# HGRN2 heads: forget-gate tiles first, with the logarithm and the exponentials moved forward

## Chip, cores and metric

The kernel runs on the 8 cores of one Trainium2 chip. Each core computes one of the 8 batch elements on its own; there is no exchange between cores. The time is the device time of the slowest core, in microseconds (us).

## What is computed

The reference is a two-layer backbone. Layer 0 is a bidirectional gated recurrence with 16 heads (HGRN2), layer 1 a bidirectional RG-LRU. The change lies in layer 0 alone. What matters of it:

```
q, v, zf, zb, g = split(h @ w_in, 5)
q = silu(q)
def forget(z):
    f = lb + (1 - lb) * sigmoid(z)
    return log(f), 1 - f
# per head and direction, in chunks of 64 tokens:
b = cumsum(log f)
o = (scores of q*exp(b), k*exp(-b), masked) @ v + (q * exp(b)) @ S
S = exp(b_last) * S + (k * exp(b_last - b))^T @ v
# readout
y = rms(o_forward + o_backward) * silu(g)
```

There are 2304 tokens (256 of context and 2048 of the latent), 16 heads, and 128 key and 128 value channels a head.

## The kernel before

All five engines run programs that are written out by hand, in an order fixed in the code, and meet through counting semaphores: an instruction waits until a counter has reached a number. Nothing reorders the work.

**Software pipeline of the heads.** `pe_heads`, `act_heads`, `dve_heads` and `pool_heads` loop over slots s = -1 to 15. In a slot, the projections of the next head `hp = s + 1` are mixed with the attention part of the head `ha = s`. Slots 0 to 14 have both; slot 15 has no projections.

**Tiles.** The projection of a head is 20 tiles t = 0 to 19. TensorE (PE) multiplies the weights of q, forward gate f, backward gate b or output gate g (i = 0, 1, 2, 3) with a block of tokens from `TBS` (bi = 0 to 3: 512 tokens, bi = 4: 256). Before, tile t has bi = t // 4 and i = t % 4, so the order is q, f, b, g in each block. The tiles alternate between two PSUM banks (`pb[k % 2]`), and `pe_proj` (L704) starts tile t when the counter `a_ev` says that tile t-2 has been evicted. `act_evict` (L1112) on ScalarE (ACT) does that: Silu for q (L1123) and g (L1127), Tanh for f and b (L1132).

**Units.** The gates are worked on in two token units: unit 0 is blocks 0 and 1 (1024 tokens, tiles 0 to 7), unit 1 the rest (1280 tokens). For a unit ScalarE takes a logarithm (`act_ln`, L1153), VectorE (DVE) does four scans over it (`dve_scan`, L1528 to L1541) and four small copies of chunk ends (`dve_ends`, L1551 to L1554, counter `v_ex`), ScalarE takes four exponentials (`act_exp`, L1159 to L1163), and VectorE forms Q and K (`dve_QK`, L1575 and L1584). The logarithm of unit 0 stands behind tile 7 of ScalarE's order, the exponentials of unit 0 behind tile 12; the ones of unit 1 stand behind tile 19. ScalarE's functions lie in table sets, and a compiler puts an ACT_TABLE_LOAD where the set changes.

**Attention part.** `KT_AT = (5, 10, 14, 16, 18)` names the tiles behind which `pe_kt` (transposes of K, L747) and one or two `pe_scores` (L785 to L790) stand; ScalarE copies the transposes (`act_kt`, L1141). `M_AT = (7, 12, 15, 17)` names the tiles behind which two `pe_M` (state products, L764) stand; `dve_states` (L1496, L1500) folds each into the running states, and a later `pe_M` waits for the states of the one two before it. `dve_mask` (L1516) turns scores into masked probabilities; scores q wait for mask q-2. Four or five projections of v (`pe_v`, L732, cast to SBUF by VectorE at L1508) stand behind tiles 9 and 14 and after tile 19, and in slots 0 to 7 a piece of modulation (`pe_wm`, L675) behind tile 17.

**End of a slot.** After tile 19 PE does the last M, the output blocks (L819 to L827) and the sums of squares (L846). ScalarE does the logarithm of unit 1, squares (L1178), reciprocal roots (L1194, L1196), the exponentials of unit 1, and at the very end `act_rates` (L1170), and only then tile 0 of the next slot. VectorE does scans, Q, K and readouts (L1592, L1596).

VectorE's order in a slot before, in the code's own words:

```python
dve_mask(e, ha, 0)
dve_states(e, ha, range(0, 2))
if hp < NH:
    dve_scan(e, hp, 0)
    dve_ends(e, hp, 0)
...
dve_vu(e, vu, 0)
dve_mask(e, ha, 1)
dve_states(e, ha, range(2, 4))
dve_mask(e, ha, 2)
if hp < NH:
    dve_QK(e, hp, 0)
```

## Time and profile before

| what | value |
|---|---|
| time, median of 3 runs | 2216.06 us (2086.45 to 2220.74) |
| the profiled execution, its own time | 2075.58 us |
| span on its slowest core, first to last instruction | 2074.0 us |
| spans of the eight cores | 2063.9 to 2074.0 us |
| mean granted TensorE clock | 0.906 to 0.911 of full |
| PE, DVE, ACT, POOL busy | 79%, 73%, 66%, 19% of the span |

The profiled execution is the one that all rows come from. Slots 0 to 14 of the head stage lie between about 140 and 1119 us of the span. A slot lasts 61.7 to 65.4 us. A timeline row gives the start in us, the duration, the engine, the source line, the operation, what it writes and reads, how many equal instructions are merged in it, and in brackets how long the engine was idle before it and what ended that idle time. A profile may miss single matmul records, so a group of 16 can read x15 and begin one record late.

### The profile page before, as it was taken

How to read it: one execution, taken by the hardware profiler on the slowest of the kernel's cores; microseconds unless marked ns; L12 is line 12 of the kernel's file. 1: busy time of each engine (PE TensorE's matmuls, PEld its weight loads, DVE VectorE, ACT ScalarE, POOL GpSimd, SP SyncE). 2: the span in 40 equal slices, each digit the busy share in tenths (PEclk: the TensorE clock that was granted, in tenths of full speed). 3: DMA queues.
4: the chain of work that ended last, by engine and by line, in shares of the span. 5: the costliest groups of instructions: out<-in, count | busy, mean ns of one | idle time of the engine just before them, and what ended most of it. 6: DMA issues, size and time to landing. Idle time of an engine off the chain costs nothing.

```text
span 2074.0 us, 34675 instructions; the slowest of 8 cores (2063.9 to 2074.0 us)
## 1 busy us (share of the span) xinstructions
PE 1640.6 (79%) x10341; PEld 870.7 (42%) x10496; DVE 1517.8 (73%) x1958; ACT 1371.4 (66%) x1727; POOL 390.1 (19%) x732
## 2 busy tenths in 40 slices
PE   2768888988889888889883879977868777776787
PEld 0335555645555455555542434432323232222333
DVE  2837677676786777777766346638999999998787
ACT  2745667666676677676664223349999999998822
POOL 1002122221222122222122200002232332313000
PEclk9789999999999999999996589988988989898889
DMA  9311331223412122221115066521323132314437
GB/s 191 106 21 32 58 69 32 43 53 59 68 32 47 29 38 49 38 42 21 25 38 88 2 147 201 187 26 18 44 31 51 21 51 31 46 21 131 113 93 217
DMA packets 121701, 135.42 MB, mean 65 GB/s; under 512 B 98064, under 2 KB 98192, under 8 KB 117418
## 3 DMA queue, kind: packets, MB, share of 16 engines
q0 software_dynamic: 42208, 54.53, 17.5%
q1 hardware_dynamic: 76240, 70.28, 11.8%
q10 hardware_dynamic: 3072, 8.39, 1.3%
q8 instruction: 90, 1.47, 0.3%
q14 instruction: 91, 0.75, 0.1%
HBM read 155.82 MB, written 36.08 MB: 93 GB/s over the span
## 4 chain that ended last, share of the span: by engine, by line
PE 38%; issue 22%; DVE 18%; ACT 17%; DMA 2%; POOLq 2%; DVEq 1%; POOL 1%; ACTq 0%; SPq 0%
PE ps L717 17%; PE ps L615 6%; PE ps L634 5%; DVE arena L1740 3%; ACT arena L1153 2%; ACT L1123 2%; ACT arena L1322 2%; DVE arena L1575 2%; DVE arena L1662 2%; POOLq L434 2%; ACT arena L1325 2%; PE ps L696 1%; ACT arena L1159 1%; DVE arena L1541 1%; DVE arena L1584 1%
## 5 line engine op out<-in xcount | busy, mean ns | idle before, releaser
L717 PE MATMUL ps<-arena 128*128 128x512 bf16 (+1 forms) x2488 | 540.8, 369 | 60.2 <-ACT arena L1123 50.3
L717 PEld LDWEIGHTS ps<-arena 128*128 128x128 bf16 x2560 | 244.7, 100 | 306.4 <-issue 100.8
L482 POOL TENSOR_SCALAR arena<-arena,small 128x128 bf16<-128x128 f32 x544 | 191.7, 377 | 601.1 <-DVE arena L1500 349.7
L972 PE MATMUL ps<-arena 128*128 128x512 bf16 (+1 forms) x628 | 174.2, 395 | 57.4 <-ACT arena L1284 51.7
L913 PE MATMUL ps<-arena 128*128 128x512 bf16 (+1 forms) x630 | 154.8, 411 | 69.7 <-DVE arena L1667 65.8
L1132 ACT ACTIVATE arena<-ps 128x512 f32<-128x512 f32 (+1 forms) x160 | 86.7, 551 | 167.7 <-PE ps L717 167.2
L1284 ACT ACTIVATE arena<-ps,rgvh 128x512 f32<-128x512 f32 (+1 forms) x320 | 180.1, 654 | 10.5 <-PE ps L972 6.7
L1500 DVE SCALAR_TENSOR_TENSOR arena<-arena,small,ps 128x128 f32<-128x128 f32 x512 | 144.5, 341 | 52.0 <-PE ps L764 48.5
L732 PE MATMUL ps<-arena 128*128 128x256 bf16 x1152 | 144.4, 281 | 37.7 <-DVE arena L1508 37.6
L1516 DVE TENSOR_TENSOR arena<-ps,mask 128x512 bf16<-128x512 f32 x144 | 93.2, 683 | 103.4 <-PE ps L790 103.3
L615 PE MATMUL ps<-arena 128*128 128x512 bf16 x562 | 128.5, 385 | 11.1 <-DMA arena<-o 9.8
L732 PEld LDWEIGHTS ps<-arena 128*128 128x128 bf16 x1152 | 111.7, 100 | 60.6 <-issue 41.4
L913 PEld LDWEIGHTS ps<-arena 128*128 128x128 bf16 x640 | 68.3, 108 | 157.4 <-issue 112.4
L514 POOL TENSOR_TENSOR arena<-arena 128x2048 f32<-128x2048 f32 x14 | 63.4, 4531 | 364.5 <-DVE arena L1716 364.5
L949 PE MATMUL ps<-arena 128*128 128x512 bf16 x498 | 116.3, 385 | 18.7 <-ACT arena L1299 17.7
L972 PEld LDWEIGHTS ps<-arena 128*128 128x128 bf16 x640 | 53.0, 103 | 178.0 <-issue 169.2
L634 PE MATMUL ps<-arena 128*128 128x512 bf16 x502 | 115.0, 386 | 9.6 <-DVE arena L1468 6.9
L1662 DVE SCALAR_TENSOR_TENSOR arena<-ps,rgv,arena 128x2047 f32<-128x2047 f32 (+1 forms) x42 | 98.1, 2335 | 17.6 <-ACT arena L1243 17.6
L1740 DVE SCALAR_TENSOR_TENSOR arena<-arena 128x2304 f32<-128x2304 f32 x32 | 81.7, 2555 | 34.3 <-ACT arena L1325 34.3
L1734 DVE SCALAR_TENSOR_TENSOR arena<-arena 128x2304 f32<-128x2304 f32 x32 | 95.3, 3013 | 6.9 <-ACT arena L1284 6.9
L1539 DVE TENSOR_TENSOR_SCAN arena<-mk,arena 128x512 f32<-128x512 bf16 (+1 forms) x32 | 43.4, 1358 | 73.1 <-ACT arena L1153 73.1
L1575 DVE SCALAR_TENSOR_TENSOR arena<-arena,small 128x512 bf16<-128x512 f32 (+1 forms) x128 | 95.9, 810 | 0.0
(179 smaller groups left out, 3236.5 us busy)
## 6 DMA issues: line engine op xcount, KB each, us to landing
arena<-hgw POOLq DMA_DIRECT2D x16, 1024.0 KB, 9.9
arena<-adaw POOLq DMA_DIRECT2D x12, 1024.0 KB, 10.2
arena<-x SPq DMA_DIRECT2D x4, 2048.0 KB, 36.3
arena<-rgw POOLq DMA_DIRECT2D x32, 256.0 KB, 6.9
arena<-x SPq DMA_DIRECT2D x16, 512.0 KB, 5.4
x<-arena SPq DMA_DIRECT2D x16, 512.0 KB, 3.0
arena<-x SPq DMA_DIRECT2D x64, 128.0 KB, 3.9
out<-arena ACTq DMA_DIRECT2D x64, 128.0 KB, 2.9
```

The source lines that it names most:

```text
L482: e.tensor_scalar(out=Sbf[di][:, n, :], in0=Tst[di][(j - 1) % 4], scalar1=RV[d][:, n:n + 1], scalar2=1.0, op0=ALU.mult, op1=ALU.mult).then ...
L615: mm = e.matmul(pb[MB[k % 4]], lhsT=lhs, rhs=wo0[:, ec, half * 512:(half + 1) * 512], start=(ec == 0), stop=(ec == 15))
L634: mm = e.matmul(bk, lhsT=lhs, rhs=wo1[:, ec, half * 512:(half + 1) * 512], start=(ec == ecs[0] and ec in (0, 14)), stop=(ec == ecs[-1] and ...
L717: mm = e.matmul(pb[k % 2][:, 0:sz], lhsT=wq[:, kc, i * 128:(i + 1) * 128], rhs=hT0[:, kc, s0:s0 + sz], start=(kc == 0), stop=(kc == 7))
L732: mm = e.matmul(pb[2][:, cc * 256:(cc + 1) * 256], lhsT=hT0[:, kc, n * 128:(n + 1) * 128], rhs=wv[:, kc, :], start=(kc == 0), stop=(kc == 7))
L913: mm = e.matmul(XL[:, s0:s0 + sz], lhsT=wx[c % 2][:, kc, :], rhs=hT1[:, kc, s0:s0 + sz], start=(kc == 0), stop=(kc == 7))
L972: mm = e.matmul(PU[u % 3][:, 0:sz], lhsT=axb[hh % 2][:, (axi * 2 + d) * 2 + ic, ao * 128:(ao + 1) * 128], rhs=xcb[hh % 2][:, ic, s0:s0 + s ...
L1284: e.activation(out=dst[:, s0:s0 + sz], in_=PU[u % 3][:, 0:sz], func=AF.Tanh, bias=rgvh[:, c, 2 * axi + d:2 * axi + d + 1], scale=0.5).then ...
L1500: e.scalar_tensor_tensor(out=t, in0=Tst[di][(j - 1) % 4], scalar=RV[d][:, n:n + 1], in1=src, op0=ALU.mult, op1=ALU.add).then_inc(v_T, 1)
L1575: e.scalar_tensor_tensor(out=Q[:, half], in0=q4[:, half], scalar=nc1v[:, h:h + 1], in1=e1[:, g], op0=ALU.mult, op1=ALU.mult).then_inc(v_Q, 1)
L1662: mm = e.scalar_tensor_tensor(out=xc[:, 256 + lo:NT + hi], in0=XL[:, 256 + lo + sh:NT + hi + sh], scalar=cw, in1=xc[:, 256 + lo:NT + hi], ...
L1740: e.scalar_tensor_tensor(out=RT[i % 2], in0=RA[i % 3], scalar=1.0, in1=RT[i % 2], op0=ALU.add, op1=ALU.mult).then_inc(r_v, 1)
```

## The change

A table `TILES` gives the block and the kind of tile t. In unit 0 the order becomes f, b of block 0, f, b of block 1, then q, g, q, g. Unit 1 keeps its order. The logarithm of unit 0 follows tile 3, its exponentials follow tile 6. The attention pieces move to `KT_AT = (5, 8, 11, 14, 16)` and `M_AT = (7, 10, 13, 15)`, and the two v pieces behind tiles 8 and 12. VectorE starts a slot with the scans of unit 0, and does Q and K of unit 0 behind the second mask. `dve_Q` waits in addition until all eight tiles of unit 0 are evicted.

```diff
-KT_AT = (5, 10, 14, 16, 18)
-M_AT = (7, 12, 15, 17)
+KT_AT = (5, 8, 11, 14, 16)
+M_AT = (7, 10, 13, 15)
+TILES = [(0, 1), (0, 2), (1, 1), (1, 2), (0, 0), (0, 3), (1, 0), (1, 3)] + [(bi, i) for bi in range(2, 5) for i in range(4)]
...
-        def pe_proj(e, h, bi, i):
-            k = (h * 5 + bi) * 4 + i
+        def pe_proj(e, h, t):
+            bi, i = TILES[t]
+            k = 20 * h + t
...
-                    if t == 9:
+                    if t == 8:
                         pe_vu(e, s, vu, 0)
-                    if t == 14:
+                    if t == 12:
                         pe_vu(e, s, vu, 1)
...
         def act_ln(e, h, u):
-            e.wait_ge(a_ev, 20 * h + (8 if u == 0 else 20))
+            e.wait_ge(a_ev, 20 * h + (4 if u == 0 else 20))
...
-                    if t == 7 and hp < NH:
+                    if t == 3 and hp < NH:
                         act_ln(e, hp, 0)
-                    if t == 12 and hp < NH:
+                    if t == 6 and hp < NH:
                         act_exp(e, hp, 0)
...
         def dve_Q(e, h, u):
             q4, Q0, Q1, _, _, e1, _, _ = qk_views(h, u)
+            e.wait_ge(a_ev, 20 * h + (8 if u == 0 else 20))
             e.wait_ge(a_E, 8 * h + 4 * u + 2)
...
-                dve_mask(e, ha, 0)
-                dve_states(e, ha, range(0, 2))
                 if hp < NH:
                     dve_scan(e, hp, 0)
                     dve_ends(e, hp, 0)
-                else:
+                dve_mask(e, ha, 0)
+                dve_states(e, ha, range(0, 2))
+                if hp == NH:
                     dve_rows(e)
-                dve_vu(e, vu, 0)
                 dve_mask(e, ha, 1)
+                if hp < NH:
+                    dve_QK(e, hp, 0)
+                dve_vu(e, vu, 0)
                 dve_states(e, ha, range(2, 4))
                 dve_mask(e, ha, 2)
-                if hp < NH:
-                    dve_QK(e, hp, 0)
+                dve_states(e, ha, range(4, 6))
                 dve_vu(e, vu, 1)
-                dve_states(e, ha, range(4, 6))
                 dve_mask(e, ha, 3)
```

The source lines of the changed kernel are two to four higher than before in these functions. ScalarE at the start of a slot, before: tile 0 (L1123, q), tiles 1 and 2 (L1132), and so on to the logarithm at L1153.

```order
L1123 ACTIVATE arena<-ps 128x512
L1132 ACTIVATE arena<-ps 128x4x2x64 x2
L1127 ACTIVATE arena<-ps 128x512
L1123 ACTIVATE arena<-ps 128x512
L1132 ACTIVATE arena<-ps 128x4x2x64
L1141 COPY arena<-ps 128x1024
L1132 ACTIVATE arena<-ps 128x4x2x64
L1127 ACTIVATE arena<-ps 128x512
L1153 ACTIVATE arena<-arena,small 128x2048
L1123 ACTIVATE arena<-ps 128x512
```

ScalarE at the same place, in the changed kernel: L1135 is Tanh, L1156 the logarithm, L1126 and L1130 are Silu of q and g, L1144 is the copy of the transposes, L1162 to L1166 are the exponentials.

```order
L1135 ACTIVATE arena<-ps 128x4x2x64 x4
L1156 ACTIVATE arena<-arena,small 128x2048
L1126 ACTIVATE arena<-ps 128x512
L1130 ACTIVATE arena<-ps 128x512
L1144 COPY arena<-ps 128x1024
L1126 ACTIVATE arena<-ps 128x512
L1162 ACTIVATE arena<-arena 128x1024
L1163 ACTIVATE arena<-arena 128x1024
L1165 ACTIVATE arena<-arena 128x1024
L1166 ACTIVATE arena<-arena 128x1024
L1130 ACTIVATE arena<-ps 128x512
```

The logarithm now stands behind four evictions instead of eight, and three evictions and a copy later come the four exponentials, which stood behind tile 12; the eviction of tile 7 (L1130) stands behind them.

VectorE at the start of a slot, before: two masks, the first states (L1496, L1500), then the scans of unit 0 and the small ends.

```order
L1516 TENSOR_TENSOR arena<-ps,mask 128x512 x2
L1496 COPY arena<-ps 128x128 x2
L1500 SCALAR_TENSOR_TENSOR arena<-arena,small,ps 128x128 x6
L1539 SCALAR_TENSOR_TENSOR arena<-mk,arena 128x512
L1541 SCALAR_TENSOR_TENSOR arena<-mk,arena 128x512
L1528 SCALAR_TENSOR_TENSOR arena<-arena,mk 128x512
L1530 SCALAR_TENSOR_TENSOR arena<-arena,mk 128x512
L1551 TENSOR_TENSOR small<-arena 128x8
L1552 COPY small<-arena 128x8
L1553 TENSOR_TENSOR small<-arena 128x8
L1554 COPY small<-arena 128x8
```

VectorE at the same place, in the changed kernel, where the scans are L1531 to L1544 and a mask is L1519.

```order
L1542 SCALAR_TENSOR_TENSOR arena<-mk,arena 128x512
L1544 SCALAR_TENSOR_TENSOR arena<-mk,arena 128x512
L1531 SCALAR_TENSOR_TENSOR arena<-arena,mk 128x512
L1533 SCALAR_TENSOR_TENSOR arena<-arena,mk 128x512
L1554 TENSOR_TENSOR small<-arena 128x8
L1555 COPY small<-arena 128x8
L1556 TENSOR_TENSOR small<-arena 128x8
L1557 COPY small<-arena 128x8
L1519 TENSOR_TENSOR arena<-ps,mask 128x512 x2
L1499 COPY arena<-ps 128x128 x2
L1503 SCALAR_TENSOR_TENSOR arena<-arena,small,ps 128x128 x6
```

The masks and the first states now stand behind the scans, which wait for the logarithm.

TensorE in the same slot from tile 6 on, before: tiles 6 and 7, an M pair (L764), tiles 8 and 9, v (L732), tile 10, transposes (L747).

```order
L717 MATMUL ps<-arena 128x512 x16
L764 MATMUL ps<-arena 128x128 x8
L717 MATMUL ps<-arena 128x512 x16
L732 MATMUL ps<-arena 128x256 x16
L717 MATMUL ps<-arena 128x512 x8
L747 MATMUL ps<-ident,arena 128x128 x8
```

TensorE from tile 6 on in the changed kernel (L719 is a projection tile, L766 M, L749 transposes, L734 v); the scores left out stand between L749 and L734.

```order
L719 MATMUL ps<-arena 128x512 x16
L766 MATMUL ps<-arena 128x128 x8
L719 MATMUL ps<-arena 128x512 x8
L749 MATMUL ps<-ident,arena 128x128 x8
...
L734 MATMUL ps<-arena 128x256 x16
L719 MATMUL ps<-arena 128x512 x16
L766 MATMUL ps<-arena 128x128 x8
```

Behind tile 8 now stand the second transposes with their scores and the first v piece, and tile 9 comes after them.

## Rows read from the trace of the kernel before

**Rows 1.** Spans and granted clock of the cores: the slowest core.

```profile
core 6: 2074.0 us, clock 0.907
```

**Rows 2.** Waits: engine, line waited for, us in total, times, longest.

```profile
PE ps L717 <- ACT arena L1123: 50.3, 31, 3.9
```

**Rows 3.** Timeline of PE in slot 7: start, duration, line, count, idle before.

```profile
620.63 7.07 PE L717 MATMUL ps<-arena 128*128 128x512 bf16 x32 [1.17 <-ACT arena L1123]
627.53 0.61 PE L747 MATMUL ps<-ident,arena 128*128 128x128 bf16 x8
...
632.24 0.61 PE L764 MATMUL ps<-arena 128*128 128x128 bf16 x8
632.69 3.62 PE L717 MATMUL ps<-arena 128*128 128x512 bf16 x16
636.14 1.91 PE L732 MATMUL ps<-arena 128*128 128x256 bf16 x16
638.95 1.67 PE L717 MATMUL ps<-arena 128*128 128x512 bf16 x7 [0.89 <-ACT arena L1123]
640.45 0.61 PE L747 MATMUL ps<-ident,arena 128*128 128x128 bf16 x8
...
641.70 3.63 PE L717 MATMUL ps<-arena 128*128 128x512 bf16 x16
```

**Rows 4.** Timeline of ACT in slot 7: evictions, logarithm, exponentials, table loads.

```profile
619.89 0.60 ACT L1123 ACTIVATE arena<-ps 128x512 f32<-128x512 f32 x1
...
624.39 0.60 ACT L1127 ACTIVATE arena<-ps 128x512 bf16<-128x512 f32 x1 [1.13 <-DVE arena L1596]
...
632.56 0.60 ACT L1127 ACTIVATE arena<-ps 128x512 bf16<-128x512 f32 x1 [1.13 <-PE ps L717]
...
634.58 2.10 ACT L1153 ACTIVATE arena<-arena,small 128x2048 f32<-128x2048 f32 x1
636.70 1.28 ACT L1123 ACT_TABLE_LOAD   x1
637.99 0.60 ACT L1123 ACTIVATE arena<-ps 128x512 f32<-128x512 f32 x1
...
646.09 1.28 ACT L1159 ACT_TABLE_LOAD   x1
...
650.45 1.04 ACT L1163 ACTIVATE arena<-arena 128x1024 f32<-128x1024 f32 x1
```

**Rows 5.** Timeline of DVE in slot 7: last readout, last small end copy, Q of unit 0.

```profile
625.17 0.69 DVE L1596 TENSOR_TENSOR arena<-arena 128x512 bf16<-128x512 f32 x1 [0.17 <-DVE arena L1592]
...
641.91 0.17 DVE L1554 COPY small<-arena 128x8 f32<-128x8 f32 x1
...
651.36 2.73 DVE L1575 SCALAR_TENSOR_TENSOR arena<-arena,small 128x512 bf16<-128x512 f32 x4
```

**Rows 6.** Timeline of PE around the M pairs behind tile 17, slot 6.

```profile
594.57 0.38 PE L764 MATMUL ps<-arena 128*128 128x128 bf16 x4 [0.82 <-DVE arena L1500]
595.60 0.38 PE L764 MATMUL ps<-arena 128*128 128x128 bf16 x4 [0.65 <-DVE arena L1500]
```

**Rows 7.** Timelines of slot 7 at tile 19: PE leaves it, ACT starts on unit 1.

```profile
664.15 0.28 PE L764 MATMUL ps<-arena 128*128 128x128 bf16 x2
...
665.09 1.28 ACT L1153 ACT_TABLE_LOAD   x1 [0.24 <-ACT arena L1127]
```

**Rows 8.** Timeline of PE, tiles 2 to 5 of slot 8.

```profile
684.59 8.75 PE L717 MATMUL ps<-arena 128*128 128x512 bf16 x32 [2.17 <-ACT arena L1123]
```

**Rows 9.** Stretches: PE, PEld, DVE, ACT, POOL busy (count), granted clock, DMA share, GB/s.

```profile
684.60:688.00 3.40, 3.40 (x9) 1.24 (x10) 3.06 (x6) 0.33 (x1) 0.00 (x0) 0.54 0.10 22
...
1091.50:1094.90 3.40, 3.40 (x15) 1.44 (x15) 3.40 (x7) 0.95 (x2) 0.00 (x0) 0.56 0.00 0
```

**Rows 10.** Timeline of PE in slot 14, which has no v pieces.

```profile
1076.26 2.46 PE L717 MATMUL ps<-arena 128*128 128x512 bf16 x8 [2.42 <-ACT arena L1123]
...
1091.47 3.18 PE L717 MATMUL ps<-arena 128*128 128x512 bf16 x7 [2.12 <-ACT arena L1132]
```

More of the change, by code:

```diff
@@ L590, in pe_norm @@
                     k = j - 6
-                    e.wait_ge(n_ev, 4 * (k // 4) + 4)
-                    pe_proj(e, 0, k // 4, k % 4)
+                    e.wait_ge(n_ev, 4 * TILES[k][0] + 4)
+                    pe_proj(e, 0, k)
         def pe_mid(e):
@@ L705, in v_units @@
             return [(g, u) for u in (range(5) if s % 2 == 0 else range(5, 9))]
-        def pe_proj(e, h, bi, i):
-            k = (h * 5 + bi) * 4 + i
+        def pe_proj(e, h, t):
+            bi, i = TILES[t]
+            k = 20 * h + t
             s0, sz = TBS[bi]
-            if bi == 0 and i == 0:
+            if t == 0:
                 e.wait_ge(ld_wq, 16 * (h + 1))
@@ L713, in pe_proj @@
                 e.wait_ge(a_ev, k - 1)
-            if h >= 2 and bi == 0 and i < 2:
-                e.wait_ge(a_rl, 5 * (h - 2) + 3 - i)
+            if h >= 2 and t < 2:
+                e.wait_ge(a_rl, 5 * (h - 2) + 3 - t)
             for kc in range(8):
@@ L853, in pe_heads @@
                     if hp < NH and (hp > 0 or t >= 12):
-                        pe_proj(e, hp, t // 4, t % 4)
+                        pe_proj(e, hp, t)
                     if ha < 0:
@@ L1047, in act_norm @@
                 if j >= 6:
-                    act_evict(e, 0, (j - 6) // 4, (j - 6) % 4)
+                    act_evict(e, 0, j - 6)
         def act_rows(e, b):
@@ L1110, in act_store, with act_evict @@
                             in_=x1s[i % 8][32 * w:32 * w + 32, :]).then_inc(st_x1[i % 8], 16)
-        def act_evict(e, h, bi, i):
+        def act_evict(e, h, t):
+            bi, i = TILES[t]
             s0, sz = TBS[bi]
@@ L1116, in act_evict @@
             s4 = su[u].rearrange("p (g c j) -> p g c j", g=4, j=64)
-            k = (h * 5 + bi) * 4 + i
+            k = 20 * h + t
             src = pb[k % 2][:, 0:sz]
@@ L1202, in act_heads @@
                     if hp < NH and (hp > 0 or t >= 12):
-                        act_evict(e, hp, t // 4, t % 4)
+                        act_evict(e, hp, t)
                     if ha < 0:
                         continue
-                    if t == 7 and hp < NH:
+                    if t == 3 and hp < NH:
                         act_ln(e, hp, 0)
-                    if t == 12 and hp < NH:
+                    if t == 6 and hp < NH:
                         act_exp(e, hp, 0)
@@ L1616, in dve_heads @@
                     dve_ends(e, hp, 0)
-                else:
+                dve_mask(e, ha, 0)
+                dve_states(e, ha, range(0, 2))
+                if hp == NH:
                     dve_rows(e)
+                dve_mask(e, ha, 1)
+                if hp < NH:
+                    dve_QK(e, hp, 0)
                 dve_vu(e, vu, 0)
-                dve_mask(e, ha, 1)
                 dve_states(e, ha, range(2, 4))
                 dve_mask(e, ha, 2)
-                if hp < NH:
-                    dve_QK(e, hp, 0)
+                dve_states(e, ha, range(4, 6))
                 dve_vu(e, vu, 1)
-                dve_states(e, ha, range(4, 6))
                 dve_mask(e, ha, 3)
```

## The prediction

> **What bounds the kernel.** I read the cores first: core 6 is the slowest, 2074.0 us at a mean clock of 0.907, and the others are close to it [rows 1]. The list of waits comes next. In the head stage TensorE waits for ScalarE before a projection tile 31 times, 50.3 us in all [rows 2]. Then the timelines of one slot, number 7, engine by engine. The reader is to see that a slot has two parts. From tile 2 (620.63) to tile 19 TensorE works with few gaps, so its own work sets the pace [rows 3]. From tile 19 on a chain of ScalarE and VectorE sets the pace: the logarithm of unit 1 begins its table load at 665.09, 0.9 us after TensorE has left tile 19 at 664.15 [rows 7], and scans, exponentials and the rates follow before tile 0 of the next head is evicted. TensorE waits at tile 2 for that chain (1.17 us idle in slot 7 [rows 3], 2.17 in slot 8 [rows 8]). This wait can't swallow a delay of the first part, since the chain itself starts behind tile 19. So the change is worth what it does to the stretch from tile 2 to tile 19.
>
> In that stretch TensorE loses time at three places. Tile 10 waits for the eviction of tile 8, which stands behind the logarithm and two table loads on ScalarE: 0.89 us idle [rows 3]. The M products behind tile 17 wait twice for VectorE's states, 0.82 and 0.65 us [rows 6]. Idle time is counted from modelled ends, which overlap the next start in these rows by about 0.15 us (632.24 + 0.61 against 632.69), so the two M waits lose about 0.1 us more each than they show, and tile 10, whose first record is missing, a little less: I take 0.8 + 1.7 = 2.5 us a slot.
>
> **The change, part by part.** The number of tiles, evictions, scans, exponentials and matmuls stays; the sum is about waits.
>
> *The units I use*, all from slot 7. A tile of 512 tokens takes 1.73 us (two, from 632.69, end under 636.14). Transposes with their scores take 641.70 - 640.45 = 1.25 us, an M pair 632.69 - 632.24 = 0.45 us, v about 1.8 us (1.91 with the modelled end) [rows 3]. An eviction starts 0.32 us after its tile ends (632.24 to 632.56), and the tile that needs the bank starts 0.74 us after the eviction starts (619.89 to 620.63) [rows 3, 4].
>
> *The logarithm behind tile 3.* Before, eviction 7 starts at 632.56 and eviction 8 at 637.99, 5.43 us later, because table load, logarithm and table load lie between. Now the same 5.43 us lie between eviction 3 (624.39) and eviction 4: 629.82 [rows 4]. Tile 6 needs that and starts at 630.56. TensorE has only tiles 4 and 5 and one set of transposes and scores to cover it: it is free at 627.53 + 1.25 = 628.78 [rows 3]. New wait: 1.8 us. Queued behind tile 6 are tile 7, the first M pair and all that follows.
>
> *The scans first.* VectorE's readouts end at 625.86, so it is free. Logarithm end to the end of the small copies was 636.68 to 642.08, 5.4 us [rows 4, 5]. Now the logarithm ends at 624.39 + 4.12 = 628.51 and the copies at 633.9. The first masks stand behind them, at 634.0, and delay nothing on TensorE, as the scores that need them come behind tile 8, at 636.7.
>
> *The exponentials behind tile 6.* Tile 6 ends at 632.3, its eviction is over at 633.2. The exponentials wait for the small copies, so their table load starts at 634.0. From table load to the last end they took 651.49 - 646.09 = 5.4 us [rows 4]: 639.4. Eviction 7 is Silu, so another table load of 1.28 us stands ahead of it: it starts at 640.7, and tile 9 can start at 641.4. TensorE meanwhile has tile 7 to 634.0, the M pair to 634.5, tile 8 to 636.2, transposes and scores to 637.5, v to 639.3. New wait: 2.2 us. Before, tiles 13 and 14, transposes, scores and v stood between the same exponentials and the tile that waited for them, and no wait of note shows there.
>
> *The M pairs and Q, K earlier.* Q waits for eviction 7 (to 641.3), then Q needs 2.7 us [rows 5] and K about as long, and the states of the second M pair follow at about 647. The third pair comes at TensorE's 654, the fourth at 659.5; each finds its states done. The 1.7 us of M waits go, and so do the 0.8 us at tile 10. What is late next is nothing on this side: the modulation piece now ends two small tiles ahead of the logarithm of unit 1 instead of two tiles and a transpose, which still leaves its copy and store a little time. Price if that cover is gone: under 0.5 us in 8 slots, 0 to 4 us.
>
> *Sum.* New waits 1.8 + 2.2 = 4.0, old ones 2.5: +1.5 us a slot, and 15 slots make +22 us. Slot 14 has no v pieces, waits 2.42 and 2.12 before [rows 10] and 1.8 and 4.0 after: much the same plus. Slot 15 and everything after it are untouched.
>
> *The clock.* TensorE's granted clock falls to its lower level (1.2 instead of 2.4 GHz) for a short stretch after it has idled or done little. In slot 8 tiles 2 to 5 take 8.75 us instead of 7.07, at a granted clock of 0.54 [rows 8, 9, 3]; seven of the 15 slots show this at tile 2. It costs 1.7 us each. In slot 14 it happens behind waits of 2.42 and 2.12 us, the second one at 0.56 [rows 9, 10]; behind the waits of 0.89 and 0.82 it never does. The new waits of 1.8 and 2.2 lie between these. The cost is bounded by 0 (the waits are too short) and 15 x 1.7 = 25 us for the second wait alone, and by 42 us if the first one brings its own stretch too, of which only some 1.1 us would count because the exponentials wait for VectorE anyway. I take one slot in three: +8 us. At the slot's end the stretches may fall otherwise than before: seven exposed ones are 12 us, and none or all 15 would make -12 or +13. I take 0 for that and keep the ends.
>
> *Table loads.* The row shows one table load of 1.28 us, starting 0.02 us after the logarithm's end, and the eviction right behind it [rows 4]. The number of loads a slot stays six: before at tile 0, logarithm, tile 8, exponentials, tile 15, logarithm; now at tile 0, logarithm, tile 4, exponentials, tile 7, logarithm. The Trainium skill, in "ScalarE: Activation LUTs", section "What ACT_TABLE_LOAD costs", adds a drain of about 1.38 us to every switch. By that page each new wait would be 2.8 us longer, and the sum some 80 us more; the trace disagrees, with no such gap around the load, and the measurement decides.
>
> The result is 2075.6 + 22 + 8 = 2105.6 us, say 2106. That stands on the profiled execution's own time, 2075.58 us (span 2074.0). The median of the runs shown, 2216.06, lies 6.8% above it, and their lowest, 2086.45, 0.5%; I predict for executions like the profiled one.
>
> **Rivals.**
>
> *A. The clock falls behind the new waits in most heads.* For it: 2.2 us is as long as the 2.12 us of slot 14 that were followed by 0.56. Against: that wait stood behind small score matmuls, while the new second wait stands behind v. The price is 2075.6 + 22 + 25 = 2123, and up to 2138 with the stretches behind tile 6 too. This is the slower side: over 2% from about 1.3 us a slot beyond the 1.5, so from four slots in five with a slow stretch on.
>
> *B. The early waits are covered and only the relief is left.* If tile 6 and tile 9 waited no longer than tile 10 did, 0.8 us each, a slot would gain 2.5 - 1.6 = 0.9 us, 14 us in all: 2062, and 2050 if the exposed slow stretches go too. For it: every switch of ScalarE in the profile of before costs TensorE under 1 us in slots with v. Against: those had 4 to 5.5 us of TensorE work as cover for each, and the code puts only 3 us behind the tile that the logarithm follows. It decides at covers of 5.4 and 6.7 us.
>
> *C. The slot's length doesn't follow TensorE's middle part*, since the chain of unit 1 hides it: 2076. Against: that chain starts 0.9 us behind tile 19 [rows 7].
>
> **How the numbers follow.** Forecast, 2090 to 2120 around 2106: 0.60. A: 0.20. B: 0.10. C: 0.10. For 8 in 10 the range goes from 2070 (C with some of B) to 2136 (most of A). About 2% is what a measurement of this kernel can tell from no change: 41.5 us, so below 2034 and above 2117. Faster gets 0.03 from the edge of B. Slower gets most of A and the edge of the forecast, 0.17. Within 2% is 0.80, with a small loss the likeliest inside it.
>
> **What would show it.** In the changed profile the timeline of TensorE should have an idle of 1.8 to 2.0 us before tile 6, released by the first Silu of a slot, and one of about 2.1 us before tile 9, released by the Silu of g. The M pairs should lose their waits of 0.82 and 0.65, and tile 10 its 0.89. ScalarE's table load ahead of the exponentials should be released by the small copies of VectorE. The distance from a slot's first eviction to its logarithm (619.89 to 634.58) should shrink by 632.56 - 624.39 = 8.2 us, and a slot grow by 1.5. Wrong would be: idle under 1 us at tile 6 (then the cover is misjudged), M waits that stay, a distance from tile 19 to tile 2 that changes by more than the clock's 1.7, or granted clocks near 0.5 in the middle of most slots (then A).

## Result, and the profile of the changed kernel

| | before | changed |
|---|---|---|
| time, median of 4 runs each | 2151.26 us (2073.84 to 2220.74) | 2108.81 us (2098.91 to 2149.55) |
| profiled execution: time, span | 2075.58, 2074.0 us | 2112.43, 2110.9 us |
| ratio of times, changed to before | | 1.0117, 95% interval 1.0078 to 1.0155 |

The change costs 1.2%. The two medians point the other way only because two of the four runs of before (2216.06, 2220.74) were disturbed; the ratio leaves disturbed runs out. The prediction gave 2106 us for executions like the profiled one, a ratio of 2106 / 2075.58 = 1.015.

The cores, to be read beside [rows 1]. The others lie between 2086.9 and 2099.2.

```profile
core: us from the first to the last instruction, mean granted TensorE clock
...
core 1: 2110.9 us, clock 0.903
```

Core 1 sets the time alone here, 11.7 us behind the next. Averaged over the eight cores the span grew from 2068.8 to 2097.2 us, by 28.4.

The waits of TensorE before a projection tile, to be read beside [rows 2]; columns: total us, times, longest us. All three groups are set by an eviction.

```profile
PE ps L719 <- ACT arena L1135: 37.3, 15, 4.5
...
PE ps L719 <- ACT arena L1130: 31.8, 15, 3.9
...
PE ps L719 <- ACT arena L1126: 26.1, 15, 2.0
```

Each group has one wait a slot: tile 2 (Tanh, L1135), tile 9 (Silu of g, L1130), tile 6 (Silu of q, L1126).

TensorE in slots 7 and 9 of core 1, with the transposes and scores left out, to be read beside [rows 3 and 6].

```profile
631.02 8.66 PE L719 MATMUL ps<-arena 128*128 128x512 bf16 x32 [2.79 <-ACT arena L1135]
...
642.55 3.61 PE L719 MATMUL ps<-arena 128*128 128x512 bf16 x16 [1.72 <-ACT arena L1126]
646.00 0.61 PE L766 MATMUL ps<-arena 128*128 128x128 bf16 x8
...
649.42 1.92 PE L734 MATMUL ps<-arena 128*128 128x256 bf16 x16
653.42 5.30 PE L719 MATMUL ps<-arena 128*128 128x512 bf16 x16 [2.08 <-ACT arena L1130]
658.55 0.61 PE L766 MATMUL ps<-arena 128*128 128x128 bf16 x8
...
672.34 0.61 PE L766 MATMUL ps<-arena 128*128 128x128 bf16 x8
...
786.31 3.61 PE L719 MATMUL ps<-arena 128*128 128x512 bf16 x16 [2.08 <-ACT arena L1130]
```

Tile 6 idles 1.72 us and tile 9 idles 2.08; the M pairs at 646.00, 658.55 and 672.34 carry no wait, where before the last of them had 0.82 and 0.65 [rows 6], and tile 10 has none either. Two of the rows are slow by themselves: the tiles from 631.02 take 8.66 us instead of 7.07, and tiles 9 and 10 in slot 7 take 5.30 us, in slot 9 (786.31), behind the same wait, 3.61. The stretches of those two:

```profile
core 1: us, PE busy (x) PEld busy (x) DVE busy (x) ACT busy (x) POOL busy (x), PEclk, DMA share, GB/s
653.40:656.80 3.40, 3.38 (x12) 1.32 (x13) 3.15 (x5) 1.86 (x3) 0.00 (x0) 0.70 0.00 0
786.30:790.00 3.70, 3.69 (x21) 1.81 (x22) 3.46 (x6) 1.85 (x3) 0.00 (x0) 1.00 0.00 0
```

The granted clock is a mean of 0.70 in the one (part of it at 1.2 GHz) and 1.00 in the other.

ScalarE in slot 7, to be read beside [rows 4].

```profile
636.38 0.60 ACT L1135 ACTIVATE arena<-ps 128x512 f32<-128x512 f32 x1 [1.13 <-PE ps L719]
637.11 1.28 ACT L1156 ACT_TABLE_LOAD   x1
638.40 2.09 ACT L1156 ACTIVATE arena<-arena,small 128x2048 f32<-128x2048 f32 x1
640.51 1.28 ACT L1126 ACT_TABLE_LOAD   x1
641.81 0.60 ACT L1126 ACTIVATE arena<-ps 128x512 f32<-128x512 f32 x1
...
645.97 1.28 ACT L1162 ACT_TABLE_LOAD   x1 [0.79 <-DVE small L1557]
...
651.38 1.28 ACT L1130 ACT_TABLE_LOAD   x1
652.67 0.60 ACT L1130 ACTIVATE arena<-ps 128x512 bf16<-128x512 f32 x1
```

Eviction 3 at 636.38, eviction 4 at 641.81: 5.43 us, and 0.74 us later tile 6. The exponentials' table load waits for VectorE's last small copy. VectorE in the same place, to be read beside [rows 5]:

```profile
640.73 1.22 DVE L1542 TENSOR_TENSOR_SCAN arena<-mk,arena 128x512 f32<-128x512 bf16 x1 [4.51 <-ACT arena L1156]
...
645.73 0.16 DVE L1557 COPY small<-arena 128x8 f32<-128x8 f32 x1
...
653.65 2.74 DVE L1579 SCALAR_TENSOR_TENSOR arena<-arena,small 128x512 bf16<-128x512 f32 x4 [3.10 <-ACT arena L1130]
```

**Where the time came from.** A slot is measured from one `act_rates` row (L1170 before, L1173 now) to the next. Means over the eight cores, each number from 16 rows a core:

| us | before | changed | more |
|---|---|---|---|
| slot 0 | 89.5 | 93.5 | 4.0 |
| slots 1 to 7 | 454.3 | 459.6 | 5.3 |
| slots 8 to 13 | 373.0 | 386.7 | 13.8 |
| slot 14 | 62.3 | 64.8 | 2.5 |
| sum | 979.1 | 1004.7 | 25.6 |

The rest of the span grew by 2.8 us. A slot in which TensorE never drops its clock on the path went from 63.7 to 65.0 us in slots 1 to 7, and from 61.7 to 62.9 in slots 8 to 13: 1.2 to 1.3 us, 18 us in 14 slots. Slot 0 adds 4.0, and 3.6 us are left for slow stretches of the clock. Those moved: before, slots 1 to 7 often had one at tile 2 (65.4 instead of 63.7); now most of slots 9 to 13 have one, there or at tile 9 (64.6 instead of 62.9), and slots 2 and 3 are 65.0 on every core. The profile records when the granted clock changes. Counted by these records in slots 1 to 13 on all eight cores (104 slots): at tile 2 there are 32 low stretches where there were 45, and in the middle of a slot 33 (11 around tile 6, 22 around tile 9) where there were 6.

### The profile page after: what moved, and what is told of

The parts are those of the page before. It is cut to its first block, busy times and chain, and to the rows that moved or that the text cites. A ratio compares the mean times of both kernels' runs of the same rounds, so it can differ in the third digit from the quotient of the medians.

```text
span 2110.9 us, 34862 instructions; the slowest of 8 cores (2086.9 to 2110.9 us)
## 1 busy us (share of the span) xinstructions
PE 1668.6 (79%) x10496; PEld 875.0 (41%) x10496; DVE 1518.0 (72%) x1958; ACT 1374.7 (65%) x1727; POOL 389.5 (18%) x732
## 4 chain that ended last, share of the span: by engine, by line
PE 41%; ACT 20%; issue 18%; DVE 16%; DMA 3%; POOLq 2%; ACTq 0%; DVEq 0%; SPq 0%; POOL 0%
PE ps L719 17%; PE ps L635 5%; PE ps L616 4%; ACT arena L1156 3%; DVE arena L1744 3%; PE ps L915 2%; PE ps L734 2%; DMA arena<-o 2%; DVE arena L1544 2%; DVE arena L1533 2%; DVE arena L1531 2%; POOLq L435 2%; ACT arena L1162 1%; PE ps L951 1%; ACT L1156 1%
## 5 line engine op out<-in xcount | busy, mean ns | idle before, releaser
L719 PE MATMUL ps<-arena 128*128 128x512 bf16 (+1 forms) x2560 | 568.9, 376 | 96.2 <-ACT arena L1135 37.3
L719 PEld LDWEIGHTS ps<-arena 128*128 128x128 bf16 x2560 | 248.7, 101 | 354.8 <-issue 164.5
L974 PE MATMUL ps<-arena 128*128 128x512 bf16 (+1 forms) x640 | 176.9, 396 | 55.8 <-ACT arena L1287 50.9
L1135 ACT ACTIVATE arena<-ps 128x512 f32<-128x512 f32 (+1 forms) x160 | 87.1, 554 | 199.5 <-PE ps L719 189.1
L915 PE MATMUL ps<-arena 128*128 128x512 bf16 (+1 forms) x640 | 154.4, 409 | 60.9 <-DVE arena L1671 58.0
L734 PE MATMUL ps<-arena 128*128 128x256 bf16 x1152 | 145.4, 282 | 37.8 <-DVE arena L1511 37.8
L951 PE MATMUL ps<-arena 128*128 128x512 bf16 x512 | 121.8, 394 | 27.6 <-ACT arena L1302 27.4
L616 PE MATMUL ps<-arena 128*128 128x512 bf16 x576 | 128.7, 383 | 12.0 <-DMA arena<-o 12.0
L734 PEld LDWEIGHTS ps<-arena 128*128 128x128 bf16 x1152 | 112.5, 101 | 60.2 <-issue 41.4
L1579 DVE SCALAR_TENSOR_TENSOR arena<-arena,small 128x512 bf16<-128x512 f32 (+1 forms) x128 | 96.0, 812 | 44.9 <-ACT arena L1130 37.7
L635 PE MATMUL ps<-arena 128*128 128x512 bf16 x512 | 117.0, 390 | 8.6 <-DVE arena L1471 6.7
L1519 DVE TENSOR_TENSOR arena<-ps,mask 128x512 bf16<-128x512 f32 x144 | 92.8, 680 | 16.8 <-PE ps L792 16.7
```

The costliest lines, as they stand in the source:

```text
L616: mm = e.matmul(pb[MB[k % 4]], lhsT=lhs, rhs=wo0[:, ec, half * 512:(half + 1) * 512], start=(ec == 0), stop=(ec == 15))
L635: mm = e.matmul(bk, lhsT=lhs, rhs=wo1[:, ec, half * 512:(half + 1) * 512], start=(ec == ecs[0] and ec in (0, 14)), stop=(ec == ecs[-1] and ...
L719: mm = e.matmul(pb[k % 2][:, 0:sz], lhsT=wq[:, kc, i * 128:(i + 1) * 128], rhs=hT0[:, kc, s0:s0 + sz], start=(kc == 0), stop=(kc == 7))
L734: mm = e.matmul(pb[2][:, cc * 256:(cc + 1) * 256], lhsT=hT0[:, kc, n * 128:(n + 1) * 128], rhs=wv[:, kc, :], start=(kc == 0), stop=(kc == 7))
L915: mm = e.matmul(XL[:, s0:s0 + sz], lhsT=wx[c % 2][:, kc, :], rhs=hT1[:, kc, s0:s0 + sz], start=(kc == 0), stop=(kc == 7))
L951: mm = e.matmul(PU[u % 3], lhsT=wg[c % 2][:, kc, :], rhs=hT1[:, kc, 256 + s0:256 + s0 + sz], start=(kc == 0), stop=(kc == 7))
```

## Experiments

Times are ratios to the kernel before, run on the same chip. The microseconds are the median of all runs of that version. Slot lengths are those of slots 1 to 7 and 8 to 13. Diffs are against the changed kernel, and where an experiment is called another one with something more, against that one. The "cover" of a wait is the work that TensorE has to do while ScalarE and VectorE get to the point that it waits for.

### 1. The first v piece behind tile 5

It moves 1.8 us of cover from the second wait to the first, and leaves the sum alone.

```diff
-                    if t == 8:
+                    if t == 5:
                         pe_vu(e, s, vu, 0)
```

> The changed kernel with its first v piece behind tile 5 instead of tile 8. Theory, one chain: the start of tile 9 is set from eviction 3 on by ScalarE and VectorE (logarithm, scans, small copies, exponentials, two table loads), so the work that TensorE has between tile 3 and tile 9 counts only as a sum. The wait at tile 6 goes from 1.7 us to about 0, the one at tile 9 from 2.1 to 3.8, and slots 2 and 3 stay at 65.0 us (within 0.3), the time within 0.5% of the changed kernel's. Rival, two separate covers: each wait is paid on its own, the wait at tile 6 goes, the one at tile 9 grows by less, and a slot is 1.5 us shorter, 22 us in all.

Measured: 1.0239 (1.0174 to 1.0304), 2136.06 us, clocks 0.885 to 0.892. TensorE in slot 3 of core 1 (from 373.18 to 439.50):

```profile
375.45 7.07 PE L719 MATMUL ps<-arena 128*128 128x512 bf16 x32 [1.11 <-ACT arena L1135]
383.60 1.92 PE L734 MATMUL ps<-arena 128*128 128x256 bf16 x16
385.39 3.61 PE L719 MATMUL ps<-arena 128*128 128x512 bf16 x16
...
396.26 4.09 PE L719 MATMUL ps<-arena 128*128 128x512 bf16 x12 [3.93 <-ACT arena L1130]
```

The wait at tile 6 is gone and the one at tile 9 is 3.93 us, 0.13 from the old sum of 3.80. From the start of eviction 3, behind which the logarithm stands, to the start of tile 9 it is 17.04 us here and in the changed kernel (medians over slots 1 to 13 of all cores), so only the sum of the cover before tile 9 counts. The slot's length and the time missed my expectation: the slot is 66.3 us and not 65.0, since the clock now falls at that wait, here and in each of slots 0 to 14 on every core:

```profile
core 1: us, PE busy (x) PEld busy (x) DVE busy (x) ACT busy (x) POOL busy (x), PEclk, DMA share, GB/s
396.30:399.70 3.40, 3.40 (x10) 1.24 (x11) 3.21 (x5) 1.26 (x3) 0.00 (x0) 0.60 0.00 0
399.70:401.30 1.60, 1.60 (x13) 0.84 (x11) 1.60 (x4) 0.54 (x1) 0.00 (x0) 1.00 0.00 0
```

Ten matmuls in the first 3.4 us at 0.60, thirteen in the next 1.6 at 1.00. Moving cover from one wait to another isn't neutral: one long wait cost 1.2% more than two short ones (1.0239 against 1.0117).

### 2. The v piece behind tile 8 computed twice

```diff
-                pe_v(e, vu[i][0], vu[i][1], min(s + (i >= 2), 8))
+                pe_v(e, vu[i][0], vu[i][1], min(s + (i >= 2), 8), 2 if i == 0 else 1)
```

The last argument of `pe_v` is new, the number of times that its 16 matmuls are run.

> The changed kernel with the 16 matmuls of the v piece behind tile 8 computed twice, the second time over the first, so that TensorE has 1.8 us more work ahead of tile 9 in 14 slots. Theory, one chain: that work disappears in the wait at tile 9 (2.1 us goes to about 0.3) and slots 2 and 3 stay at 65.0; the slow stretches of the clock behind tile 9 go, which gives back 0 to 8 us. Rival: TensorE's own work sets the pace, and 14 x 1.8 = 25 us are added.

Measured: 1.0081 (1.0047 to 1.0116), 2102.65 us. Slot 3 of core 5, where v and the evictions stand one line lower:

```profile
378.69 3.61 PE L719 MATMUL ps<-arena 128*128 128x512 bf16 x16 [1.72 <-ACT arena L1127]
...
385.56 3.67 PE L735 MATMUL ps<-arena 128*128 128x256 bf16 x32
389.56 3.61 PE L719 MATMUL ps<-arena 128*128 128x512 bf16 x16 [0.33 <-ACT arena L1131]
```

The 1.75 us of added work went into the wait (2.08 to 0.33) and the slots stayed at 65.0. TensorE's work behind tile 8 isn't on the path in this kernel. Of the 22 low stretches around tile 9 in slots 1 to 13 none is left, and of the 11 around tile 6, where 1.72 us of wait remain, 3; but 38 stand at tile 2 where there were 32, so all heads together gained only 3.6 us (1001.1 against 1004.7). The intervals of this run and of the changed kernel overlap.

### 3. Masks and states ahead of the scans on VectorE

```diff
+                dve_mask(e, ha, 0)
+                dve_states(e, ha, range(0, 2))
                 if hp < NH:
                     dve_scan(e, hp, 0)
                     dve_ends(e, hp, 0)
-                dve_mask(e, ha, 0)
-                dve_states(e, ha, range(0, 2))
```

> The changed kernel with VectorE's order at the slot's start as before the change: first masks and states ahead of the scans. Theory, one chain: the first states wait for the M pair behind tile 7, so the scans start some 8 to 9 us later than in the changed kernel, the exponentials with them, and the wait at tile 9 goes from 2.1 to about 10 us; slots of 65.0 become 73 to 74, the kernel about 125 us slower than the changed one. Rival, the exponentials wait mostly for ScalarE's own queue: under 2 us a slot, 30 us.

Measured: 2257.57 us in one run, slots of mostly 75.1 to 75.3 and 73.2 to 75.3. The wait came out as expected, the slot 1 to 2 us longer than that, as the expectation had no term for the clock. Core 2, TensorE and then VectorE:

```profile
405.14 3.61 PE L719 MATMUL ps<-arena 128*128 128x512 bf16 x16 [1.72 <-ACT arena L1126]
...
424.59 5.22 PE L719 MATMUL ps<-arena 128*128 128x512 bf16 x16 [10.66 <-ACT arena L1130]
```

```profile
409.22 0.49 DVE L1499 COPY arena<-ps 128x128 f32<-128x128 f32 x2 [4.74 <-PE ps L766]
...
411.59 1.29 DVE L1542 TENSOR_TENSOR_SCAN arena<-mk,arena 128x512 f32<-128x512 bf16 x1
```

The states wait for the M pair behind tile 7, the scans stand behind the states, the exponentials behind the scans, tile 9 behind the exponentials: 10.66 us instead of 2.08. The added wait of 8.6 us and the slow clock behind it (5.22 for 3.61) make the 10.1 us of a slot. Once the exponentials stand behind tile 6, the scans have to stand first.

### 4. Every table switch covered

The two blocks of ScalarE keep the banks from being freed for 5.4 us (table load, logarithm, table load) and 6.7 us (645.97 to 652.67 in the rows above: table load, exponentials, table load). Here v stands behind tile 5 (in the first) and tile 11 (in the second), with the exponentials behind tile 9, and VectorE does Q and K one step later.

```diff
-                    if t == 8:
+                    if t == 5:
                         pe_vu(e, s, vu, 0)
-                    if t == 12:
+                    if t == 11:
                         pe_vu(e, s, vu, 1)
...
-                    if t == 6 and hp < NH:
+                    if t == 9 and hp < NH:
                         act_exp(e, hp, 0)
...
-                if hp < NH:
-                    dve_QK(e, hp, 0)
                 dve_vu(e, vu, 0)
                 dve_states(e, ha, range(2, 4))
                 dve_mask(e, ha, 2)
+                if hp < NH:
+                    dve_QK(e, hp, 0)
```

> The changed kernel with the first v piece behind tile 5, the second behind tile 11, the exponentials of unit 0 behind tile 9, and VectorE taking the v cast, the second states and the third masks ahead of Q and K. Theory, one chain: TensorE has 6.4 us of work between eviction 3 and tile 6 and as much between tile 9 and tile 12, both waits are under 0.3 us, the M waits stay away, and slots of 65.0 become about 61, those of 63.0 about 59: 40 us (2%) faster than before the change, 60 to 70 us faster than the changed kernel. Rival, ScalarE's six table loads a slot cost TensorE the same wherever they stand: within 10 us of the changed kernel.

Measured: 0.9816 (0.9770 to 0.9862), 2047.82 us, slots of 61.2 and 59.2, and 943.4 us for all heads. Slot 3 of core 7:

```profile
355.17 7.07 PE L719 MATMUL ps<-arena 128*128 128x512 bf16 x32 [1.11 <-ACT arena L1135]
363.32 1.92 PE L734 MATMUL ps<-arena 128*128 128x256 bf16 x16
365.11 3.61 PE L719 MATMUL ps<-arena 128*128 128x512 bf16 x16
...
378.86 1.92 PE L734 MATMUL ps<-arena 128*128 128x256 bf16 x16
380.66 3.79 PE L719 MATMUL ps<-arena 128*128 128x512 bf16 x16
```

No wait is left between tile 2 and tile 19. The slot is 3.8 us shorter than with the change, the 3.80 us of its two waits, and 2.5 shorter than before, the sum of the old waits in the prediction. So the waits are the change's whole cost per slot, and the reordering is worth 1.8% once TensorE has work to put beside both blocks. How much of that the early logarithm itself gives isn't shown: no run moves the v pieces in the kernel before to cover its waits of 2.5 us.

### 5. The order of the tiles alone

```diff
-KT_AT = (5, 8, 11, 14, 16)
-M_AT = (7, 10, 13, 15)
+KT_AT = (5, 10, 14, 16, 18)
+M_AT = (7, 12, 15, 17)
...
-                    if t == 3 and hp < NH:
+                    if t == 7 and hp < NH:
                         act_ln(e, hp, 0)
-                    if t == 6 and hp < NH:
+                    if t == 12 and hp < NH:
                         act_exp(e, hp, 0)
```

The v pieces (behind 9 and 14) and VectorE's order are those of before too, and the logarithm waits for eight evictions again.

> The order of the tiles alone: f, b, f, b, q, g, q, g, while the logarithm (behind tile 7), the exponentials (behind tile 12), the attention pieces and VectorE's order are those of the kernel before. Theory: all tiles and evictions cost the same in any order and the waits at tile 10 and at the M pairs stay, so slots keep 63.7 us (2, 3) and 61.7 (9, 11) where the clock is not low at tile 2; the time within 0.5% of before. Rival: the order itself costs, by a table load more or by evictions that wait for their buffer, 1.3 us a slot, 20 us.

Measured: 1.0016 (1.0002 to 1.0029), 2087.11 us, slots of 63.7 and 61.7, waits of 0.89 at tile 10 and 0.82 and 0.65 at the M pair, as before. Slot 0 is longer, 91.9 us in the mean against 89.5. Slots 1 to 7 add 2.1 us in the sum, with 55 low stretches at tile 2 in slots 1 to 13 where there were 45; a slot without one is as long as before. ScalarE at its start, on core 0:

```profile
164.83 1.28 ACT L1135 ACT_TABLE_LOAD   x1 [24.68 <-DVE arena L1588]
166.12 1.09 ACT L1135 ACTIVATE arena<-ps 128x512 f32<-128x512 f32 x2
```

In the kernel before, on core 6, the first tile was q:

```profile
162.52 1.28 ACT L1123 ACT_TABLE_LOAD   x1 [24.28 <-PE ps L717]
...
164.94 0.60 ACT L1132 ACTIVATE arena<-ps 128x512 f32<-128x512 f32 x1 [0.53 <-DVE arena L1584]
```

Its Silu waited only for TensorE, and the Tanh behind it for VectorE's K (L1584 there, L1588 here). With f first the wait for K stands ahead of everything, and the table load and the first tile's eviction come behind it: K ends near 164.8 in both, and the second eviction starts at 164.94 before and about 166.6 here. The same row stands in the changed kernel at 165.27. So the order costs some 2.4 us once (slot 0 differs by up to 7 us between the cores of one execution, and these rows account for 1.7), and no wait in a steady slot.

### 6. The attention pieces earlier, the rest as before

The logarithm is back behind tile 7 and waits for eight evictions, the exponentials are behind tile 12, and VectorE's order is that of before.

```diff
-                    if t == 3 and hp < NH:
+                    if t == 7 and hp < NH:
                         act_ln(e, hp, 0)
-                    if t == 6 and hp < NH:
+                    if t == 12 and hp < NH:
                         act_exp(e, hp, 0)
```

> The changed kernel with the logarithm and the exponentials of unit 0 back behind tiles 7 and 12 and VectorE's order as before; what is left of the change is the order of the tiles and the earlier attention pieces. Theory: tile 10 no longer waits (transposes, scores and v behind tile 8 cover the logarithm), the exponentials are covered by the v piece and tiles 13 and 14, but the M pair behind tile 15 now waits for states that stand behind Q and K on VectorE, some 2 to 3 us; a slot is as long as before within 0.7 us, the time within 1% of before. Rival: the earlier pieces alone bring the whole relief of 2.5 us a slot, 35 us.

Measured: 1.0133 (1.0110 to 1.0156), 2110.4 us, slots of 64.7 to 68.2 and 62.7 to 67.2. My expectation missed. Slot 3 of core 7:

```profile
403.55 0.38 PE L766 MATMUL ps<-arena 128*128 128x128 bf16 x4 [2.62 <-DVE arena L1503]
404.58 0.38 PE L766 MATMUL ps<-arena 128*128 128x128 bf16 x4 [0.65 <-DVE arena L1503]
```

VectorE at that place: Q (L1579) waits for the exponentials, K, a cast and the states stand behind it.

```profile
396.62 2.74 DVE L1579 SCALAR_TENSOR_TENSOR arena<-arena,small 128x512 bf16<-128x512 f32 x4 [3.49 <-ACT arena L1163]
...
402.29 2.15 DVE L1503 SCALAR_TENSOR_TENSOR arena<-arena,small,ps 128x128 f32<-128x128 f32 x8
```

The states of the pair before are thus late. The earlier pieces thus need the earlier logarithm; alone they make a wait of 3.3 us in place of 1.5, and the clock falls around it in 40 of the 104 slots.

### 7. The exponentials behind tile 9

As experiment 4, VectorE's order too, with the v pieces left behind tiles 8 and 12.

```diff
-                    if t == 6 and hp < NH:
+                    if t == 9 and hp < NH:
                         act_exp(e, hp, 0)
```

> The changed kernel with the exponentials behind tile 9 and VectorE's order of the covered version, the v pieces staying behind tiles 8 and 12. Theory: the wait at tile 6 stays 1.7 us; the exponentials start later than their data, and their 6.4 us are covered by tiles 10 and 11, an M pair, transposes and scores, 5.2 us with their gaps, and no longer by v: tile 12 waits 1.2 to 1.9 us instead of tile 9's 2.1. Slots 2 and 3 are 64.3 to 64.9 us instead of 65.0. Rival: it was the distance between logarithm and exponentials that mattered, and a slot loses the whole 2.1 us.

Measured: 1.0026 (0.9999 to 1.0052), 2091.4 us, slots of 64.5 and 62.5. Slot 3 of core 3:

```profile
376.84 3.61 PE L719 MATMUL ps<-arena 128*128 128x512 bf16 x16 [1.72 <-ACT arena L1126]
...
394.14 1.89 PE L719 MATMUL ps<-arena 128*128 128x512 bf16 x8 [1.74 <-ACT arena L1135]
```

The second wait moves with the exponentials to tile 12 and is 0.34 us shorter, about what the slot gains (65.0 to 64.5). The heads gain 13.9 us in all (990.8 against 1004.7), of which 14 x 0.5 = 7 is this; with it go slow stretches in the middle of a slot, 8 in 104 slots where the changed kernel has 33. None of the 8 stands behind the wait at tile 12.

### 8. Experiment 1 with tile 8 computed three times

```diff
                     if t == 5:
                         pe_vu(e, s, vu, 0)
...
-            for kc in range(8):
+            for kc in (2 * list(range(8)) if h > 0 and t == 8 else []) + list(range(8)):
```

> The kernel with its first v piece behind tile 5, in which tile 8 of heads 1 to 15 is computed three times over (16 matmuls more, 3.5 us a slot), so that TensorE works where it idled for 3.9 us ahead of tile 9. Theory, the slots of 66.3 to 68 us there come from a low clock behind that wait and from nothing else: the wait falls to 0.4, the clock stays up, and slots 2 and 3 are 65.0 us, so that 3.5 us of added work make each slot 1.3 us shorter or more, 20 us or more in all. Rival: the v piece behind tile 5 costs by itself, and the slots keep their 66.3 or grow to 68 and above.

Measured: 1.0083 (1.0059 to 1.0106), 2100.9 us, slots of 65.0 and 62.9. Slot 3 of core 3:

```profile
379.95 5.34 PE L719 MATMUL ps<-arena 128*128 128x512 bf16 x24
...
386.93 3.61 PE L719 MATMUL ps<-arena 128*128 128x512 bf16 x16 [0.48 <-ACT arena L1130]
```

3.5 us more work in a slot fill the wait of 3.93 to 0.48, tile 9 starts 17.05 us behind eviction 3 as it did, the low stretches in the middle of slots 1 to 13 go from 104 to 0, and the kernel is 1.5% faster than experiment 1. What experiment 1 lost in a slot was the clock at its long wait.

### 9. Experiment 7 with the second v piece behind tile 11

```diff
-                    if t == 12:
+                    if t == 11:
                         pe_vu(e, s, vu, 1)
```

> The version with the exponentials behind tile 9 and, in addition, the second v piece behind tile 11 instead of 12, the first still behind tile 8. Theory: v moves to the side of the exponentials on which it covers, and the wait at tile 12 (1.7 us) goes to 0.2 or less; the wait at tile 6 stays 1.7 us. Slots 2 and 3 go from 64.5 to 62.9 us, those of 62.5 to 61.0, and the time is 0.7 to 1.3% under that of before. Rival: one tile's place is too small a move to matter, and slots stay within 0.3 us of 64.5.

Measured: 0.9941 (0.9918 to 0.9965), 2075.41 us; a small miss. The wait at tile 12 is gone, and slots 9 to 13 are mostly 61.0 to 61.2. But slots 2 to 7 are nearly all 64.6 to 65.2 instead of 63.0, with a slow stretch at tile 2 in most, in slot 2 of five cores at tile 6.

### 10. Experiment 4 with four extra matmuls ahead of tile 1

```diff
-            for kc in range(8):
+            for kc in (2 * [0, 7] if h > 0 and t == 1 else []) + list(range(8)):
```

> The covered version with four matmuls more ahead of tile 1 of heads 1 to 15 (two of its eight, twice over), 0.9 us of work in TensorE's wait at tile 2. Theory: the slots of 60.9 there have a low clock at tile 2, those of 59.2 have not; less idle time at the slot's end makes fewer of them, and the work itself hides in the wait, so the time falls by 0 to 8 us (0 to 0.4%) against the covered version. Rival: evictions 0 and 1 come later by the added work, and every slot grows by up to 0.9 us, 13 us in all.

Measured: 0.9785 (0.9763 to 0.9807), 2040.93 us, and 938.0 us for all heads against 943.4 in experiment 4. Slots 9 to 13 are mostly 59.2 to 59.5 here and mostly 60.9 to 61.2 there, where the clock is low at tile 2. In slots 1 to 13 there are 10 low stretches at tile 2 here and 34 there. The two time intervals overlap, so this is shown by the slots and not by the time. It is the fastest version, 3.3% under the changed kernel by the ratios.

## Why the prediction came out as it did

Three steps failed. The clock's term took the slot's end at 0, and it gave back 2.8 us. The first pass of the stage had no term of its own, and slot 0 cost 4.0 us. And "about 2% is what a measurement can tell" put a loss of 1.5% in the class of no change, where the interval is 0.4% to either side of 1.2%. The mechanism that the prediction rests on, two waits for two old ones, held.

**Right: what sets a slot.** Waits between tile 2 and tile 19 lengthen the slot one for one: taking 3.80 us away took 3.8 (experiment 4). Rival C (the middle part is hidden anyway) falls by the same number.

**Right: the two waits, their places and releasers.** I said 1.8 and 2.2 us (2.1 by my own rows, 641.4 - 639.3); they are 1.72 and 2.08. The chain behind them (logarithm, scans, small copies, exponentials, table load) runs as worked out: I had tile 9 at 641.4 - 624.39 = 17.0 us behind eviction 3, and it is 17.04. Experiments 1, 2 and 8 moved TensorE's work about and left that at 17.04 to 17.05, and experiment 3 moved the scans and made it 25.6. The old waits went. Rival B (covers suffice) falls. A slot grew by 3.80 - 2.5 = 1.3 us instead of 1.5, the term being 18 us in 14 slots where I had 22 in 15.

**Right: table loads.** There are six a slot as before. The logarithm ends at 640.49 and the next load starts at 640.51. The Trainium skill, in "ScalarE: Activation LUTs", section "What ACT_TABLE_LOAD costs", has a drain of 1.38 us beside a load; by it, as an estimate, the two waits would have been 2.8 us longer each. The rows have no room for it, and the measurement decides.

**Missed: the clock at the slot's end.** I guessed a slow stretch behind the new waits in one slot of three, 8 us, and nothing at the slot's end. The first half was close: low stretches around tiles 6 and 9 are there in 44 of 120 slots, in 3 to 10 of 15 depending on the core. But it is a difference that counts, and before there were a few in the middle of slots too, which I had ruled out ("it never does", of the old waits, read on core 6). In slots 1 to 13 it is 33 against 6, at 1.7 us each and over eight cores +5.7 us. TensorE in slot 7 of core 0, in the kernel before:

```profile
663.49 0.38 PE L764 MATMUL ps<-arena 128*128 128x128 bf16 x4 [0.82 <-DVE arena L1500]
664.85 0.38 PE L764 MATMUL ps<-arena 128*128 128x128 bf16 x4 [0.97 <-DVE arena L1500]
```

Behind these two the granted clock is 0.50 from 665.2 to 668.6, and so it is in this slot on five of the eight cores. At the slot's end, where I took 0, the stretches at tile 2 went from 45 to 32, -2.8 us: slots 1 to 7 lost most of theirs and slots 9 to 13 gained some. The net is about 3 us, and the table leaves 3.6. The ends of -12 and +13 that I kept for that place were wide enough. Rival A (low clock in most heads) isn't what the changed kernel does, but experiment 1 shows that it was near: the same 3.8 us in one piece bring it about in every slot, at 1.2%.

**Missed: slot 0.** It cost 4.0 us. About 2.4 of it is the order of the tiles (experiment 5), which I had priced at nothing: the first eviction of the stage now is one that waits for VectorE's K. The trace of before held a row for it, the Tanh that waited for K at 164.94, but the rows that I worked from are of slots 6, 7, 8 and 14. Slot 0 isn't like them: it lasts 86.3 to 93.1 us before the change, and not the 61.7 to 65.4 given above for a slot. The other 1.6 is the growth of any slot and 0.3 more.

**The class.** "Within 2%, with a small loss the likeliest" holds as a size. But the interval of 0.8 to 1.6% doesn't reach zero: this is a real loss, and the prediction filed it with the cases that change nothing. Its own sum, +1.5%, would have been told from zero by such an interval too.

**The sum.** Predicted +30.0 us: 22 of waits, 8 of clock, 0 for slot 0. Found, as a mean of the cores, +28.4: 18 of waits, 3.6 of clock, 4.0 for slot 0, 2.8 behind the heads. The last is less than what cores differ by there (947 to 960 us in one execution), and I don't explain it. That the totals agree within 2 us is partly luck: the waits and the clock came out 8.4 us lower, and slot 0 and the rest, which had no term, put 6.8 back. The profiled execution's 2112.43 us stands on core 1, 11.7 us behind the next, core 6: it loses 8.9 in the head slots (slots 4 to 8 at 66.2 to 68.3) and 4.2 behind them, and gains 1.4 ahead of them.

**Left open.** Why the clock falls behind a wait of 2.08 us in one slot and not in the next: the rows around both read alike. And why cores 1 and 3 had more such stretches than the others.

## What to carry to other kernels

Before moving a step of a second engine forward, write down how long its block (table load, function, table load) keeps the banks from being freed, and count the first engine's work that stands between; move that work along with the step. Where a wait can't be avoided, two short ones can be cheaper than one long one, and even useless work in it can pay. Read the first pass of a pipeline by itself: an order that costs nothing in a steady pass can put a wait for the previous stage ahead of everything.

## What the runs showed of the hardware that was not expected

- At a wait of 3.93 us before tile 9 TensorE's clock fell to its lower level in 104 of 104 slots (experiment 1: a mean of 0.60 over the 3.4 us behind it). At the wait of 2.08 us in the same place it did in 22 of 104 (the changed kernel), at 0.33 to 0.48 us in none (experiments 2 and 8). At a wait of 1.72 us before tile 6 it did in 3 to 11 of 104. One such stretch costs about 1.7 us.
- Work that nobody needs recovered it: 16 more matmuls a slot made a kernel 1.5% faster (experiments 1 and 8).
- Slow stretches come in rows: one in nearly each of slots 2 to 7 of experiment 9 (64.6 and more where 63.0 would do), and in 4 of the 48 slots 2 to 7 of experiment 4, which differs from it in one v piece. Why is open.
